# Stick-breaking scores as rounded passes over all 128 rows, keys in two stacked parts, rotary tables stored later

## What was changed

Queries and keys of the stick-breaking heads are kept in two rounded parts. ScalarE rounds each finished tile (hi), GpSimd subtracts (lo, written over the tile), and both parts are stored, so the scratch tensor has twice the size. On the way back, a head's keys are loaded with hi on rows 0 to 63 and lo on rows 64 to 127, and its queries twice, on both halves of the rows. A score step is then four rounded matmuls over 128 rows instead of two float32 ones over 64: for each head, the hi part of the queries and then the lo part, each against the stacked keys. Keys are loaded by halves of 512 into three buffers and queries by blocks of 128 into three buffers, each load waiting for the scores that used the buffer before. The stores of the rotary tables are planned behind the first pair's steps.

```diff
-    q, k, v = m.take(2, S), m.take(2, S), m.take(2, NB, P)
+    k, q, v = (m.at("stick_keys", A_Y, F32R, 3, 2, HALF), m.at("stick_queries", A_Y + 3 * S, F32R, 3, 2, 2, P),
+               m.at("stick_values", A_Y + 4 * S + HALF, F32, 2, NB, P))
+    m.clear(top=A_Y + 6 * S + HALF, end=A_T + 16)
+    key_hi = [m.at("key_hi", A_RES + (1 + n) * S, F32R, S) for n in range(2)]
+    key_lo = m.at("key_lo", A_RES + 5 * S, F32R, 3, S)
...
+        split_tiles = [j for j in held if FRONT[j][0] in "qk"]
+
         def stores_before(r):
 
             return sum(t % 3 == r % 3 and FRONT[j][0] in "qk" for t, j in enumerate(held[:r]))
+
+        def key_stored(j):
+
+            r = turn(j)
+            return stored[r % 3], 32 * (stores_before(r) + 1)
+
+        def last_of_block(n):
+
+            return max(u for u, (i, b, _, _) in enumerate(plan.steps) if NB * i + b == n)
+
+        def last_of_half(g):
+
+            return max(u for u, (i, _, first, _) in enumerate(plan.steps) if 2 * i + first // HALF == g)
...
-                yield 60.0
+                yield plan.at[per_pair]
...
-            def stick():
+            def stick_values():
                 for i in range(SB_H // 2):
                     yield max(pair_ready(i) + 3.0, plan.at[(i - 1) * per_pair + 3] + 2.0 if i >= 2 else 0.0)
-                    for what in ("q", "k"):
-                        r = turn(FRONT.index((what, i)))
-                        sp.wait_ge(stored[r % 3], 16 * (stores_before(r) + 1))
...
-                    to = staged[i % 2]
-                    sp.dma_start(q[:, i % 2], d["in1"][i]).then_inc(to, 16)
-                    sp.dma_start(k[:, i % 2], d["in1"][i + SB_H // 2]).then_inc(to, 16)
-                    sp.dma_start(v[:, i % 2], d["v_sb"][i]).then_inc(to, 16)
+                    sp.dma_start(v[:, i % 2], d["v_sb"][i]).then_inc(staged[i % 2], 16)
+
+            def stick_keys():
+                for g in range(SB_H):
+                    i, half = g // 2, g % 2
+                    yield max(pair_ready(i) + 2.0, plan.at[last_of_half(g - 3)] + 2.0 if g >= 3 else 0.0)
+                    sp.wait_ge(*key_stored(FRONT.index(("k", i))))
+                    if g >= 3:
+                        sp.wait_ge(z_done, last_of_half(g - 3) + 1)
+                    for part in range(2):
+                        sp.dma_start(k[64 * part:64 * part + 64, g % 3].bitcast(F32),
+                                     d["in1"][i + SB_H // 2, part][:, half * HALF:(half + 1) * HALF].rearrange("(e r) t -> r e t", e=2)).then_inc(k_in[g % 3], 16)
+
+            def stick_queries():
+                for n in range(SB_H // 2 * NB):
+                    i, b = n // NB, n % NB
+                    yield max(pair_ready(i) + 2.5, plan.at[last_of_block(n - 3)] + 2.0 if n >= 3 else 0.0)
+                    if b == 0:
+                        sp.wait_ge(*key_stored(FRONT.index(("q", i))))
+                    if n >= 3:
+                        sp.wait_ge(z_done, last_of_block(n - 3) + 1)
+                    for rows in range(2):
+                        sp.dma_start(q[64 * rows:64 * rows + 64, n % 3].rearrange("r h e t -> r (h e) t").bitcast(F32),
+                                     d["in1"][i, :, :, b * P:(b + 1) * P].rearrange("h (e r) t -> r (h e) t", e=2)).then_inc(q_in[n % 3], 16)
+
+            def key_lows_out():
+                for t, j in enumerate(split_tiles):
+                    kind, i = FRONT[j]
+                    yield max(pace(unit_at(j, 1) + 1) + 6.0, t_root[1] + 7.0 + 0.01 * t)
+                    sp.wait_ge(lo_done, 2 * DC + t + 1)
+                    sp.dma_start(d["in1"][i + (SB_H // 2 if kind == "k" else 0), 1], key_lo[:, turn(j) % 3].bitcast(F32)).then_inc(stored[turn(j) % 3], 16)
...
-                    s, queries = i % 2, slice(b * P, (b + 1) * P)
+                    block, g = NB * i + b, 2 * i + first // HALF
                     if u % per_pair == 0:
-                        pe.wait_ge(staged[s], 48 * (i // 2) + 48)
+                        pe.wait_ge(staged[i % 2], 16 * (i // 2) + 16)
+                    pe.wait_ge(k_in[g % 3], 16 + 32 * (g // 3 + 1))
+                    pe.wait_ge(q_in[block % 3], 16 + 32 * (block // 3 + 1))
                     if u >= 2:
                         pe.wait_ge(fall_done, u - 1)
                         pe.wait_ge(rise_done, u - 1)
                     for e in range(2):
-                        rows = slice(64 * e, 64 * e + 64)
-                        mm = pe.matmul(z_ps[u % 2][:, e, 0:w], q[rows, s, queries], k[rows, s, first:first + w], start=True, stop=True,
-                                       skip_group_check=True)
+                        for part in range(2):
+                            mm = pe.matmul(z_ps[u % 2][:, e, 0:w], q[:, block % 3, part, e], k[:, g % 3, e, 0:w], start=part == 0, stop=part == 1,
+                                           skip_group_check=True)
                     mm.then_inc(z_done, 1)
...
             def keys_out():
-                for n, (j, h) in enumerate(units):
+                for t, j in enumerate(split_tiles):
                     kind, i = FRONT[j]
-                    if h == 1 and kind in ("q", "k"):
-                        yield max(pace(n + 1) + 1.5, t_root[1] + 3.0 + 0.01 * n)
-                        r = turn(j)
-                        act.wait_ge(unit_kept, n + 1)
-                        act.dma_start(d["in1"][i + (SB_H // 2 if kind == "k" else 0)], res[:, r % 3]).then_inc(stored[r % 3], 16)
+                    yield max(pace(unit_at(j, 1) + 1) + 1.5, t_root[1] + 3.0 + 0.01 * t)
+                    r = turn(j)
+                    act.wait_ge(unit_kept, unit_at(j, 1) + 1)
+                    if t >= 2:
+                        act.wait_ge(*key_stored(split_tiles[t - 2]))
+                    act.activation(key_hi[t % 2], res[:, r % 3], ACT.Copy).then_inc(hi_done, 1)
+                    act.wait_ge(hi_done, 2 * DC + t + 1)
+                    act.dma_start(d["in1"][i + (SB_H // 2 if kind == "k" else 0), 0], key_hi[t % 2].bitcast(F32)).then_inc(stored[r % 3], 16)
...
+            def key_lows():
+                for t, j in enumerate(split_tiles):
+                    yield max(pace(unit_at(j, 1) + 1) + 2.8, t_root[1] + 4.5 + 0.01 * t)
+                    pool.wait_ge(hi_done, 2 * DC + t + 1)
+                    pool.tensor_tensor(key_lo[:, turn(j) % 3], res[:, turn(j) % 3], key_hi[t % 2].bitcast(F32), ALU.subtract).then_inc(lo_done, 1)
...
+                        if i and h == 0:
+                            dve.wait_ge(*key_stored(split_tiles[5 + i]))
...
-    "rope": (2, P, S), "in1": (8, P, S), "v_sb": (SB_H // 2, P, NB * P),
+    "rope": (2, P, S), "in1": (8, 2, P, S)
...
```

More of the change, by code:

```diff
@@ L402, in first_block @@
     m.clear(top=A_Y, end=A_T)
-    q, k, v = m.take(2, S), m.take(2, S), m.take(2, NB, P)
+    k, q, v = (m.at("stick_keys", A_Y, F32R, 3, 2, HALF), m.at("stick_queries", A_Y + 3 * S, F32R, 3, 2, 2, P),
[3 more added lines that the diff above has]
+    key_lo = m.at("key_lo", A_RES + 5 * S, F32R, 3, S)
     left, share, turned = m.take(2, 2, HALF + 1), m.take(3, 2, HALF), m.take(3, HALF)
-    so_three = m.at("o_stick", A_Y + 13 * S, F32, 3, S)
+    so_three = m.at("o_stick", A_Y + 13 * S + 16, F32, 3, S)
+    assert m.top <= A_Y + 13 * S + 16
     ao = Split(m.at("attended_hi", A_Y, F32R, DC, S), m.at("attended_lo", A_Y + DC * S, F32R, DC, S))
-    m.clear(top=A_T)
+    m.clear(top=A_T + 16)
     so_last, vt = m.take(S), m.take(S)
@@ L598, in sum_of @@
         return h * (DC - 1) + max(j, 1)
-    with phase(nc, "params_in", "consts_in", "levels_in", "x_a", "x_b", "x_c", "x_d", "x_e", "x_f", "pos_in", "reduced", "sines", "signed", "tables_out",
+    with phase(nc, "params_in", "consts_in", "levels_in", "loaded_a", "loaded_b", "loaded_c", "loaded_d", "loaded_e", "loaded_f", "pos_in", "reduced", "sines", "signed", "tables_out",
                "squared", "gathered", "added", "summed", "logged", "rooted", "hi_done", "lo_done",
@@ L614, in first_block @@
                "pre_logged", "pre_rooted", "roots_ready", "u_scaled", "u_hi", "u_even", "u_odd", "z_kept") as (
-            block, params_in, consts_in, levels_in, x_a, x_b, x_c, x_d, x_e, x_f, pos_in, reduced, sines, signed, tables_out, squared, gathered,
+            block, params_in, consts_in, levels_in, loaded_a, loaded_b, loaded_c, loaded_d, loaded_e, loaded_f, pos_in, reduced, sines, signed, tables_out, squared, gathered,
             added, summed, logged, rooted, hi_done, lo_done, weights_a, weights_b, w_hi, w_lo, unit_done,
@@ L628, in first_block @@
         staged, landed, stored = (staged_a, staged_b), (weights_a, weights_b), (stored_a, stored_b, stored_c)
-        x_in, r_in = (x_a, x_b, x_c, x_d, x_e, x_f), (r_a, r_b, r_c, r_d)
+        loaded = (loaded_a, loaded_b, loaded_c, loaded_d, loaded_e, loaded_f)
+        x_in, q_in, k_in, r_in = loaded, loaded[0:3], loaded[3:6], (r_a, r_b, r_c, r_d)
```

(10 more changed lines are left out.)

## The computation

```python
def stick_breaking_block(q_blk, k_pre, v_pre, t0):
    ...
    z = jnp.einsum('bqhd,bkhd->bhqk', q_blk, k_pre).astype(jnp.float32) * SB_SCALE
    ...
    strict = s_idx[None, :] < t_idx[:, None]
    sp = jnp.where(strict, jax.nn.softplus(z), 0.0)
    excl = lax.cumsum(sp, axis=3, reverse=True) - sp
    log_a = jax.nn.log_sigmoid(z) - excl
    a = jnp.where(strict, jnp.exp(log_a), 0.0)
    return jnp.einsum('bhqk,bkhd->bqhd', a.astype(v_pre.dtype), v_pre)

def first_block(...):
    ...
    u = rmsnorm(h, attn_norm_g[l])
    proj = jnp.einsum('bsd,de->bse', u, w_in[l])
    q_sb, k_sb, v_sb, c_q, c_kv, k_rope = jnp.split(proj, splits, axis=-1)
    ...
```

## Where the time went without the edit

| | before |
|---|---|
| median of three runs, us | 3031.95 (3028.99 to 3036.27) |
| the profiled execution, us | 3026.25 |
| its span, us | 3024.5 |
| granted TensorE clock, mean | 0.988 |
| TensorE matmuls busy, us | 2886.4 (95%) |
| VectorE busy, us | 1751.6 (58%) |
| ScalarE busy, us | 1212.9 (40%) |
| GpSimd busy, us | 625.3 (21%) |
| data moved by DMA, MB | 337.97 |

### Its profile

How to read it: one execution, slowest core, us unless ns; L and a number is a source line. 1 busy time by engine, 2 the same in 40 slices (tenths; PEclk the granted TensorE clock), 3 DMA queues, 4 the chain that set the end, 5 groups by cost and what they waited for, 6 DMA issues and landing times. The chain is left out here.

```text
span 3024.5 us, 42543 instructions
## 1 busy us (share of the span) xinstructions
PE 2886.4 (95%) x16915; PEld 2287.1 (76%) x16915; DVE 1751.6 (58%) x2371; ACT 1212.9 (40%) x1847; POOL 625.3 (21%) x359
## 2 busy tenths in 40 slices
PE   8999898999999999999999999999999999989996
PEld 6675567788887888777777677787777788878885
DVE  4556767565554222765558777767565333348856
ACT  4334755443333112444642333424444333534233
POOL 1111013344442222430000000000000244422234
PEclk9999999999999999999999999999999999999998
DMA  4221000333336222343732212214232233456643
GB/s 157 95 86 72 22 22 12 128 129 109 111 112 229 91 91 95 139 168 100 133 91 64 68 57 68 75 53 151 95 122 94 87 112 125 154 202 252 228 146 125
DMA packets 146340, 337.97 MB, mean 112 GB/s; under 512 B 12640, under 2 KB 53856, under 8 KB 145888
## 3 DMA queue, kind: packets, MB, share of 16 engines
q1 hardware_dynamic: 119072, 270.49, 27.2%
q10 hardware_dynamic: 27072, 64.76, 5.5%
HBM read 234.54 MB, written 97.52 MB: 110 GB/s over the span
## 5 line engine op out<-in xcount | busy, mean ns | idle before, releaser
L2405 PE MATMUL psum<-normed_hi,w_hi 128*128 128x512 f32 x984 | 418.8, 426 | 3.4 <-PEq L185 3.4
L2407 PE MATMUL psum<-normed_hi,w_lo 128*128 128x512 f32 x984 | 386.3, 393 | 0.0
L2406 PE MATMUL psum<-normed_lo,w_hi 128*128 128x512 f32 x984 | 385.1, 391 | 0.0
L1556 POOL TENSOR_TENSOR w_lo<-raw,w_hi 128x1024 fp32r<-128x1024 f32 x79 | 197.8, 2504 | 656.1 <-ACT w_hi L1238 617.1
L2405 PEld LDWEIGHTS psum<-normed_hi,w_hi 128*128 128x128 f32 x984 | 186.0, 189 | 49.8 <-issue 14.6
L3798 POOL TENSOR_TENSOR w_lo<-raw,w_hi 128x1024 fp32r<-128x1024 f32 x1 | 3.4, 3415 | 1057.6 <-ACT w_hi L2047 1057.6
L2407 PEld LDWEIGHTS psum<-normed_hi,w_lo 128*128 128x128 f32 x984 | 185.4, 188 | 41.0
L2406 PEld LDWEIGHTS psum<-normed_lo,w_hi 128*128 128x128 f32 x984 | 186.3, 189 | 36.8 <-issue 6.2
L2047 ACT ACTIVATE buffer<-psum,par 128x512 f32<-128x512 f32 (+1 forms) x131 | 93.4, 714 | 270.9 <-PE psum L2407 256.6
L1238 ACT ACTIVATE w_hi<-raw 128x1024 fp32r<-128x1024 f32 x79 | 83.2, 1053 | 289.9 <-PE psum L1118 255.0
L1851 DVE TENSOR_TENSOR res<-psum,res 128x512 f32<-128x512 f32 x80 | 55.2, 690 | 211.2 <-PE psum L1118 211.2
(11 more groups left out here) (571 smaller groups left out, 7337.1 us busy)
## 6 DMA issues: line engine op xcount, KB each, us to landing
raw<-in_w_in SPq DMA_DIRECT2D x75, 512.0 KB, 4.6
scratch_in<-buffer ACTq DMA_DIRECT2D x59, 512.0 KB, 2.7
raw<-in_w_mlp SPq DMA_DIRECT2D x42, 512.0 KB, 3.6
scratch_gate<-gate_out ACTq DMA_DIRECT2D x60, 256.0 KB, 2.0
gate_in<-scratch_gate SPq DMA_DIRECT2D x27, 512.0 KB, 4.3
scratch_hid<-hidden_out ACTq DMA_DIRECT2D x44, 256.0 KB, 4.3
split_plain<-scratch_y SPq DMA_DIRECT2D x20, 512.0 KB, 7.6
raw<-in_w_br SPq DMA_DIRECT2D x18, 512.0 KB, 4.7
```

Source lines behind the costliest of these rows:

```text
L1556: pool.tensor_tensor(to[1].lo, to[0], to[1].hi.bitcast(F32), ALU.subtract).then_inc(w_lo, 1)
L2405: pe.matmul(out, hi, xh, start=k == 0, stop=False)
L2406: pe.matmul(out, hi, xl, start=False, stop=False)
L2407: mm = pe.matmul(out, lo, xh, start=False, stop=k == DC - 1)
```

## Forecast, written ahead of the run

TensorE's own work was taken to bound the stage beside the projection, the sigmoid-scan-product chain after it. Shorter scores give 3.4 us plus perhaps half of 2 us, added work fits: 3027 us, 8 times in 10 between 3017 and 3037.

## On the chip

The kernel needs nearly the same time, 0.24% more.

The changed kernel took 3037.89 us (median of 20 runs, 3032.50 to 3041.84) against 3029.84 us of the kernel before (20 runs, 3024.15 to 3036.65). The ratio is 1.0024, with a 95% interval of 1.0016 to 1.0032: slower by some 7 us. I had forecast 3027 us.

What follows compares the result with a forecast made beforehand.

Steps and rivals of the forecast that it cites:

- Shorter scores: Stick-breaking score steps: 512-wide step from 1.06 to 0.91 us, saving 3.4 us beside the projection, 4 to 5 us in all.
- Roundings and subtractions: Eight added roundings on ScalarE, 1.06 us each, and eight subtractions on GpSimd, 2.47 us each, fit over some 200 us.
- Moving the rotary stores only clears the queue for these loads: Queue of the query and key loads: moving the rotary stores only clears it for them; no size given.
- Three buffers of queries and keys: Loads for the score steps: three buffers keep them a step ahead; no size given.
- The way to the other side: Small loads, late in one queue, stop TensorE 1 us at some twelve of 48 steps; near 3040 us.

## Review

### Why the prediction was wrong

The main cause, shown: the change put eight rotary stores into SyncE's in-order queue directly ahead of a weight load that the change's new loads of queries and keys had already made late. The weight load was issued at 173.91 us, against 158.45 us in the kernel before and 165.47 us with the stores behind it, so about 7 us of the delay are the new loads and 8.4 us the stores. That cost 12.00 us between two score steps (18.30 us apart instead of 6.30 us), of which TensorE stood still for 10.73 us. With nothing changed but these stores one place later in the queue, the kernel took 3027.10 us instead of 3037.89 us, a ratio of 0.9988 (0.9977 to 1.0000) instead of 1.0024 (1.0016 to 1.0032). The stop needs both: with the stores alone moved and float32 scores there is none at this place, and with rounded scores and the stores at their old place there is none here either, but one at the old place; that kernel took 3035.57 us, ratio 1.0020 (1.0012 to 1.0029).

- Shorter scores, 4 to 5 us in all: the mechanism was right, the size somewhat small. I had taken a 512-wide score step down from 1.06 to 0.91 us, and 0.91 us is what it takes. But the distance between two 512-wide steps fell by 0.27 us (8.99 to 8.72), not 0.15: the entry from the projection's rounded passes fell from 0.32 to 0.22 us as well. Around the one stop the changed kernel won 2.61 us up to step 14 and 5.16 us from step 15 on, 7.8 us together; by the closest pair of the kernels with float32 and with rounded scores the second part is only 2.3 us, so 5 to 8 us is what the runs bear out.
- Roundings and subtractions, 1.06 and 2.47 us each, that fit into idle time: they took 1.05 and 2.56 us. With all of them in place, and the stores and two weight loads put in another order, the kernel still took only 3019.31 us.
- "Moving the rotary stores only clears the queue for these loads": this is the step that failed, twice over. I priced the move, and what the new transfers in the same queue do to the weight loads, at nothing. The stores held SyncE's queue for 6.92 us in the kernel before and for 8.41 us in the changed one, and both times a weight load stood behind them. ScalarE rounds weights and computes sigmoids in one order, so a late weight stops the attention. At the old place this cost the kernel before a stop at 80 to 100 us: with the stores alone moved, and float32 scores, it took 3023.07 us (ratio 0.9981, 0.9972 to 0.9990) and the fourth score step came 7.79 us earlier. That gain was there to be had, and the changed kernel got none of it: its fourth step starts at 101.05 us, against 101.08 us before.
- Three buffers of queries and keys that "keep the loads a step ahead": true of these loads, and beside the point. TensorE was not held up for want of them; it was the weight loads behind them that came late. At the stop of 80 to 100 us ten such loads took 6.6 us of the queue ahead of one weight load (61.59 to 68.21 us), and the store of a low part, which waits for GpSimd, stood until 81.32 us ahead of the next. With those two orders turned as well as that of the rotary stores, the kernel took 3019.31 us, ratio 0.9969 (0.9956 to 0.9981).
- The way to the other side, small loads late by 1 us at twelve steps and 3040 us in all: the end was near, by luck; the mechanism was right in the queue and wrong in what it holds up. The price came as one stop of 12 us, and what was late was not the small loads but a weight load of 512 KB behind them. The forecast of 3027 us also started from three runs with a median of 3031.95 us; twenty runs gave 3029.84 us, so the change itself, forecast at 4.9 us less and measured at 8.1 us more, was misjudged by 13.0 us and not by the 10.9 us between forecast and result.

The sum, by the starts of the last score step: 12.0 us lost at the stop, 7.8 us won on the other steps, most of it by the shorter scores, and nothing from the early place that the stores had left, so 4.2 us behind. The spans differ by 6.7 us and the medians by 8.0 us. The 2.5 us between the last score step and the end of the profiled executions stay open: the work there is the same, and 20 runs of the kernel before alone lie between 3024.15 and 3036.65 us.

That the rounded scores pay is shown more weakly than the cause of the loss. Against the kernel with float32 scores and the stores moved, the last score step of the kernel with rounded scores and all three orders turned is 5.20 us earlier (369.02 against 374.22 us), but this is one execution of each, and the intervals of their ratios, 0.9956 to 0.9981 and 0.9972 to 0.9990, overlap.

The Trainium skill, page "DMA: Bandwidth & Descriptors", section "Issuing engines are not separate DMA queues", says of the time that a sequencer takes to start a DMA that it "is usually small relative to the DMA itself". Of single transfers the trace of this case shows nothing against it: in the changed kernel one rotary store of 128 KB was issued in 0.53 to 1.69 us, and the late weight load of 512 KB in 0.85 us, of 8.7 us from its issue to its landing. But issue times add up in one queue: the eight stores together took 8.41 us, about as long as that load took to land.

### What to carry to other kernels

When a change moves or adds transfers in an in-order queue, list the queue in the new order with the time that each issue takes, and ask for every load behind the new ones when its consumer wants it; here the cost was not at the moved transfer but at the next large load behind it. Count a transfer that waits for another engine with all of its wait, since everything behind it waits too. Where one engine does two streams of work in one order, as ScalarE does with weights and sigmoids, a late load of one stream stops the other. Look for such a wait in the kernel before too: a line that waits for a DMA just before the stage that bounds the kernel was here both a gain to be had and a sign of what a reordering can break.

### What the runs showed of the hardware

The time to issue a transfer did not go by its bytes. A load of 512 KB over 128 rows was mostly issued in 0.33 to 0.64 us, and directly behind the eight rotary stores in 0.85, 1.17 and 1.65 us (the changed kernel, the kernel before with the stores alone moved, and the changed one with the stores at their old place); a query load of 128 KB took 0.62 us in the median, and a rotary store of 128 KB 0.87 to 1.32 us on average (6.92 and 10.59 us for eight). Whether the shape or what else was under way makes the difference was not tried.

Two float32 score matmuls of 64 rows, one per head, with 512 columns each, took 1.06 us together. Four rounded passes of 128 rows took 0.91 us, so stacking both parts on the rows is worth 0.15 us of the step itself, and not half of it. The Trainium skill, page "FP8 and Floating Point Precision", section "TensorE Precision Notes", says that true float32 takes four passes through the array; at 0.23 us a pass, an estimate by that page, two heads one after the other would take 1.8 us. The Trainium skill, page "TensorE: Matmul & The Clock Gate", section "Part 3: Packing small matmuls — row/col tiling", says that matmuls of few rows run concurrently on distinct groups of rows; the 1.06 us agree with the two heads having overlapped, though no run here shows the overlap by itself.

After TensorE had stood still for 10.73 us, its granted clock was 0.54 on average over the next 3.3 us, near the lower of its two levels, 1.2 and not 2.4 GHz. 512-column passes of the projection took 0.63 us instead of 0.39 us there; of the 12.00 us that were lost, about 1.3 us are over and above the idle time.
